# Router products in four column groups, moved fillers and last-tile products, and the last squares of the second norm in two halves

**Profile.** How to read it: one execution, slowest core, us unless ns; L and a number is a source line. 1 busy time by engine, 2 the same in 40 slices (tenths; PEclk the granted TensorE clock), 3 DMA queues, 4 the chain that set the end, 5 groups by cost and what they waited for, 6 DMA issues and landing times.

```text
span 889.6 us, 13643 instructions
## 1 busy us (share of the span) xinstructions
PE 876.1 (98%) x5554; PEld 500.4 (56%) x5554; DVE 463.6 (52%) x1014; ACT 207.8 (23%) x457; POOL 181.3 (20%) x164
## 2 busy tenths in 40 slices
PE   8999999999999989999999999999999999999998
PEld 5588875455665543333333333344688888866653
DVE  2764542457673356640941923548635542354756
ACT  2211213345554220010010010014201111543330
POOL 3212221000002036041041010033201303096000
PEclk9999999999999999999999999999999999999999
DMA  9945549224010749999999999971382101610002
GB/s 327 335 114 190 190 157 387 96 95 190 1 48 0 282 156 338 386 420 421 424 424 421 426 425 428 404 272 48 111 159 94 62 24 59 212 62 1 1 1 95
DMA packets 54831, 184.30 MB, mean 207 GB/s; under 512 B 15048, under 2 KB 15716, under 8 KB 48496
## 3 DMA queue, kind: packets, MB, share of 16 engines
q1 hardware_dynamic: 46368, 162.41, 48.6%
q0 software_dynamic: 4912, 14.18, 4.4%
q10 hardware_dynamic: 3488, 6.82, 2.0%
HBM read 168.70 MB, written 16.79 MB: 209 GB/s over the span
## 4 chain that ended last, share of the span: by engine, by line
PE 86%; DVE 4%; DMA 3%; POOL 2%; issue 2%; ACT 2%; SPq 0%; POOLq 0%; DVEq 0%; ACTq 0%
PE psum L1012 21%; PE psum L1216 16%; PE psum L1231 9%; PE psum L1114 6%; PE psum L916 5%; PE psum L1062 4%; PE psum L1039 4%; PE psum L1483 3%; PE psum L1368 2%; PE psum L1321 2%; PE psum L1076 2%; PE psum L1093 2%; PE psum L1430 2%; PE psum L1464 1%; PE psum L975 1%
## 5 line engine op out<-in xcount | busy, mean ns | idle before, releaser
L1216 PE MATMUL psum<-ring,buf_a 128*32 128x512 f32 x1296 | 165.9, 592 | 1.5 <-issue 1.5
L1216 PEld LDWEIGHTS psum<-ring,buf_a 128*32 128x32 f32 x1296 | 50.5, 110 | 95.4 <-issue 93.5
L2804 POOL DMA_INDIRECT buf_b<-xq_d,o_sb x48 | 53.2, 1109 | 159.3 <-DVE buf_a L2330 126.9
L2358 DVE TENSOR_TENSOR pT<-buf_d,psum 32x128 f32<-32x128 f32 x128 | 49.5, 387 | 67.6 <-PE psum L1216 65.9
L1231 PE MATMUL psum<-ring,s_buf 128*32 128x512 f32 x672 | 83.4, 592 | 0.0
L2735 POOL TENSOR_TENSOR qk_st<-qk_st,half 128x8 f32<-128x8 f32 x26 | 43.6, 1678 | 160.2 <-DVE qk_st L2424 74.4
L1012 PE MATMUL psum<-ring,buf_a 128*128 128x256 f32 x320 | 70.9, 380 | 0.0
L1978 DVE TENSOR_TENSOR s_buf<-s_buf,psum 128x512 f32<-128x512 f32 x52 | 35.3, 685 | 61.2 <-PE psum L1012 58.7
L1012 PE MATMUL psum<-ring,buf_b 128*128 128x256 f32 x288 | 64.8, 380 | 0.0
L1012 PEld LDWEIGHTS psum<-ring,buf_a 128*128 128x128 f32 x320 | 60.1, 190 | 8.2 <-issue 0.4
L1012 PEld LDWEIGHTS psum<-ring,buf_b 128*128 128x128 f32 x288 | 53.9, 190 | 7.5 <-issue 0.6
(11 more groups left out here) (336 smaller groups left out, 1324.1 us busy)
## 6 DMA issues: line engine op xcount, KB each, us to landing
ring<-in_moe_w_up SPq DMA_DIRECT2D x14, 2048.0 KB, 17.2
ring<-in_moe_w_down SPq DMA_DIRECT2D x14, 2048.0 KB, 16.6
ring<-in_moe_w_gate SPq DMA_DIRECT2D x13, 2048.0 KB, 14.5
ring<-in_w_in SPq DMA_DIRECT2D x7, 2048.0 KB, 14.7
ring<-in_w_ada SPq DMA_DIRECT2D x6, 2048.0 KB, 9.4
ring<-in_da_w_in SPq DMA_DIRECT2D x5, 2048.0 KB, 15.9
buf_c<-in_moe_w_gate SPq DMA_DIRECT2D x3, 2048.0 KB, 13.4
y_d<-ring POOLq DMA_DIRECT2D x1, 5632.0 KB, 22.1
```

The lines of the kernel that those rows point to most:

```text
L1216: last = mm(buf("mm", n)[rows, :], x_part[:, j, k, :], moe_weights(moe_load(q, m, r), KD)[:, k, :], start=(k == 0), stop=(k == KD - 1))
L2358: last = V.tensor_tensor(hid[s % 2][SUB * to:SUB * (to + 1), j * P:(j + 1) * P].rearrange("p (k a) -> p k a", k=FC), sg[s % 3][rows, colum ...
L2804: pool.indirect_dma_start(out=xg[:, s % 2, j * 256:(j + 1) * 256], out_offset=None, in_=xn_quarters, in_offset=bass.IndirectOffsetOnAxis(a ...
```

**Timings so far.**

| | before |
|---|---|
| time, median of 3 runs | 891.4 us (891.25 to 894.61) |
| profiled execution, its own time | 891.35 us |
| profiled execution, span | 889.6 us |
| TensorE busy | 876.1 us (98%) |
| VectorE busy | 463.6 us (52%) |
| ScalarE busy | 207.8 us (23%) |
| GpSimd busy | 181.3 us (20%) |
| DMA | 184.30 MB, mean 207 GB/s |
| granted TensorE clock, mean | 1.00 |

**Reference program.**

```python
SEQ, D_MODEL, N_GROUPS, EXPERTS_PER_GROUP, TOP_K_IN_GROUP = 512, 1024, 4, 4, 2
# first block
x = x + diff_attention(rmsnorm(x, norm_mix), ...)
x = x + hier_moe(rmsnorm(x, norm_ffn), w_group, b_group, w_router, b_router, w_gate, w_up, w_down)
# hier_moe: 4 group logits and 16 expert logits per token (20 columns);
# one group, two experts in it, weights by softmax;
# y = sum over the two of weight * (silu(h @ w_gate[e]) * (h @ w_up[e])) @ w_down[e]
# second block: cn = rmsnorm(ctx) * (1 + sc_c) + sh_c; vc = cn @ w_in[:, v part] (the "cv" products)
```

**Patch.** The router's weights are padded from 20 to 32 columns, and the product of contraction block k goes to column group k mod 4 of the array, so each group of 32 output partitions holds a partial sum of two blocks. The turn back to token rows is a product with `four_sum`, a 128x20 matrix that adds the four partial sums, instead of a transpose. The context's transposes and two of the `cv` pieces move ahead of the last tile's transposes, one behind them; then 5, 5 and 3 pieces follow where 3, 4 and 9 stood. The `last_T` products, their one-hot picks on VectorE and their copy on ScalarE move from the expert steps to directly behind the row numbers. The last tile's squares are summed in two halves of 512 columns, the first before the second half of the tile is added. `picks` becomes a view of the router's weight buffer.

```diff
@@ before, from line 169 @@
         todo += [("up", b), ("up", c), ("down", a)]
-        if q == 0:
-            todo.append(("last_T", 0))
         todo.append(("down", b))
@@ before, from line 302 @@
     lam = sb("lam", [P, 4])
-    w_rt = sb("w_rt", [P, KD, 20])
+    w_rt = sb("w_rt", [P, KD, 32])
+    four_sum = sb("four_sum", [P, 20])
     b_rt = sb("b_rt", [P, 20])
@@ before, from line 324 @@
     r_m = sb("r_m", [P, 6, TT])
-    picks = sb("picks", [P, 2, TT, EXPERTS])
+    picks = w_rt[:, 0:4, :].rearrange("p (c t) (h e) -> p c (t h) e", c=2, e=EXPERTS)
     sel_pad = sb("sel_pad", [P, 2 * TT + 1, EXPERTS])
@@ before, from line 357 @@
     sel = sel_pad[:, TT:2 * TT, :]
-    logit_T = pT[0:20, 0, :]
+    logit_T = pT[:, 0, :]
     last_pick = o_sb[:, 0:512]
@@ before, from line 493 @@
     book("sc", "cv")
+    for m in (2, 3):
+        book("tp", "cxT", m)
     for b in range(2):
         book("tp", "xT2_last", b)
-    for m in (2, 3):
-        book("tp", "cxT", m)
     book("mm", "router_T")
     book("mm", "g_x", 0)
     book("mm", "router")
     book("mm", "g_x", 1)
     book("mm", "places")
     book("mm", "ids")
+    book("mm", "last_T")
     for name, m in moe_steps():
         if name in ("gate", "up"):
             book("mm", name, m)
         elif name == "down":
             book("sc", "down", m)
-        elif name == "last_T":
-            book("mm", "last_T")
     for t in range(TT):
@@ before, from line 619 @@
     ms_ready = sem("ms_ready")
+    last_ssq_half = sem("last_ssq_half")
     rstd_ready = sem("rstd_ready")
@@ before, from line 1145 @@
-        pe.wait_ge(w_rt_ready, 1)
+        pe.wait_ge(w_rt_ready, 3)
         n_r = turn["mm", "router_T"]
         claim(pe, "mm", n_r)
-        def router_three(lo, hi):
-
-            for k in range(lo, hi):
-                drained(pe, "tp", turn["tp", "xT2", k])
-                mm(buf("mm", n_r)[0:20, 0:LAST], w_rt[:, k, :], xT2[:, k, 0:LAST], start=(k == 0), stop=(k == KD - 1))
+        def router_product(k, lo, hi):
+
+            group = slice(32 * (k % 4), 32 * (k % 4 + 1))
+            return mm(buf("mm", n_r)[group, lo:hi], w_rt[:, k, :], xT2[:, k, lo:hi], start=(k < 4), stop=(k >= 4))
@@ before, from line 1160 @@
-        router_three(0, 6)
+        for k in range(KD):
+            drained(pe, "tp", turn["tp", "xT2", k])
+            router_product(k, 0, LAST)
+        cx_transposes(2)
+        cx_transposes(3)
+        cv_products(0, 2)
         pe.wait_ge(xs2_ready, TT)
         for b in range(2):
             n = turn["tp", "xT2_last", b]
             claim(pe, "tp", n)
             transposes(n, [xs2_rows(TT - 1, k) for k in range(4 * b, 4 * b + 4)])
-        router_three(6, KD)
+        cv_products(2, 3)
         for k in range(KD):
             drained(pe, "tp", turn["tp", "xT2_last", k // 4])
-            last = mm(buf("mm", n_r)[0:20, LAST:SEQ], w_rt[:, k, :], xT2[:, k, LAST:SEQ], start=(k == 0), stop=(k == KD - 1))
+            last = router_product(k, LAST, SEQ)
         fill(last, "mm", n_r)
@@ before, from line 1177 @@
         for t in range(TT):
-            last = transpose(buf("mm", n)[:, t * 20:(t + 1) * 20], logit_T[:, t * P:(t + 1) * P], ident[0:20, 0:20])
+            last = mm(buf("mm", n)[:, t * 20:(t + 1) * 20], logit_T[:, t * P:(t + 1) * P], four_sum[:], start=True, stop=True)
         fill(last, "mm", n)
         gate_row(1)
-        cx_transposes(2)
-        cx_transposes(3)
-        cv_products(0, 3)
+        cv_products(3, 8)
         n = turn["mm", "places"]
@@ before, from line 1192 @@
-        cv_products(3, 7)
+        cv_products(8, 13)
         n = turn["mm", "ids"]
@@ before, from line 1200 @@
         fill(last, "mm", n)
-        cv_products(7, CT * KD)
+        cv_products(13, CT * KD)
+        n = turn["mm", "last_T"]
+        claim(pe, "mm", n)
+        for i in range(2 * TT):
+            c, t = i % 2, i // 2
+            pe.wait_ge(last_ready, i + 1)
+            last = mm(buf("mm", n)[:, t * P:(t + 1) * P], slot_pick[:, c * TT + t, :], ident[:],
+                      start=(c == 0), stop=(c == 1))
+        fill(last, "mm", n)
@@ before, from line 1242 @@
                 down(s)
-            elif name == "last_T":
-                n = turn["mm", "last_T"]
-                claim(pe, "mm", n)
-                for i in range(2 * TT):
-                    c, t = i % 2, i // 2
-                    pe.wait_ge(last_ready, i + 1)
-                    last = mm(buf("mm", n)[:, t * P:(t + 1) * P], slot_pick[:, c * TT + t, :], ident[:],
-                              start=(c == 0), stop=(c == 1))
-                fill(last, "mm", n)
@@ before, from line 1661 @@
-        norm2_squares(TT - 1)
+        t = TT - 1
+        for c in range(2):
+            drained(act, "mm", turn["mm", "w_out", 2 * t + c])
+            ins = S.activation(xs2[:, t, c * CH:(c + 1) * CH], x[:, t, c * CH:(c + 1) * CH], ACT.Square,
+                               accum_out=ssq[:, 0:1] if c == 0 else ssq[:, 4 + t:5 + t])
+            if c == 0:
+                ins.then_inc(last_ssq_half, 1)
+            else:
+                ins.then_inc(ssq_ready, 1)
+        cx_copies(2)
+        cx_copies(3)
         n = turn["tp", "xT2_last", 0]
         filled(act, "tp", n)
         drain(S.copy(xT2[:, 0:4, LAST:SEQ], buf("tp", n).rearrange("p (k n) -> p k n", k=4)), "tp", n)
         n = turn["mm", "router_T"]
         filled(act, "mm", n)
-        drain(S.copy(logit_T, buf("mm", n)[0:20, :]), "mm", n)
+        drain(S.copy(logit_T, buf("mm", n)), "mm", n)
@@ before, from line 1680 @@
         gate_row_copy(1)
-        cx_copies(2)
-        cx_copies(3)
         n = turn["sc", "cv"]
         filled(act, "sc", n)
         drain(S.copy(cv_kept, buf("sc", n)), "sc", n)
+        n = turn["mm", "last_T"]
+        filled(act, "mm", n)
+        drain(S.copy(last_pick, buf("mm", n)), "mm", n)
@@ before, from line 1711 @@
                 y_copy(s)
-            elif name == "last_T":
-                n = turn["mm", "last_T"]
-                filled(act, "mm", n)
-                drain(S.copy(last_pick, buf("mm", n)), "mm", n)
@@ before, from line 2101 @@
         link(V.tensor_scalar(quarter[:], quarter[:], 4.0 * NO_ROW, None, ALU.add))
-        V.tensor_tensor(w_rt[:], w_rt[:], gain2[:].unsqueeze(2).to_broadcast([P, KD, 20]), ALU.mult).then_inc(w_rt_ready, 1)
+        V.memset(w_rt[:, :, 20:32], 0.0).then_inc(w_rt_ready, 1)
+        V.tensor_reduce(four_sum[:], ident[:].rearrange("p (g c) -> p c g", g=4)[:, 0:20, :], AX.X, ALU.add).then_inc(w_rt_ready, 1)
+        V.tensor_tensor(w_rt[:, :, 0:20], w_rt[:, :, 0:20], gain2[:].unsqueeze(2).to_broadcast([P, KD, 20]),
+                        ALU.mult).then_inc(w_rt_ready, 1)
         dve.wait_ge(lam_exp, 1)
@@ before, from line 2164 @@
                     c = int(name[-1])
+                    if (m, c) == (TT - 1, 1):
+                        dve.wait_ge(last_ssq_half, 1)
+                        V.tensor_scalar(ms[:, 0:1], ssq[:, 0:1], 1.0 / D, EPS, ALU.mult, ALU.add)
                     n = turn["mm", "w_out", 2 * m + c]
@@ before, from line 2189 @@
-        norm2([TT - 1])
+        dve.wait_ge(ssq_ready, 4 + TT)
+        V.scalar_tensor_tensor(out=ms[:, 3 + TT:4 + TT], in0=ssq[:, 3 + TT:4 + TT], scalar=1.0 / D, in1=ms[:, 0:1],
+                               op0=ALU.mult, op1=ALU.add).then_inc(ms_ready, 1)
+        dve.wait_ge(rstd_ready, 4 + TT)
+        V.tensor_scalar(xs2[:, TT - 1, :], x[:, TT - 1, :], rstd[:, 3 + TT:4 + TT], None, ALU.mult).then_inc(xs2_ready, 1)
         n = turn["tp", "xT2_last", 1]
@@ before, from line 2271 @@
               "mm", n)
+        def last_picks():
+
+            link(V.tensor_scalar(slot_f[:], at_row, -1.0, float((SETS - 1) * P), ALU.mult, ALU.add))
+            for i in range(2 * TT):
+                c, t = i % 2, i // 2
+                j = c * TT + t
+                V.tensor_scalar(slot_pick[:, j, :], slots_iota, slot_f[:, j:j + 1], weight[:, c, t:t + 1],
+                                ALU.is_equal, ALU.mult).then_inc(last_ready, 1)
+
+        last_picks()
+
         def spill_places():
@@ before, from line 2302 @@
             V.tensor_copy(row_i[:], row_f[:]).then_inc(rows_ready, 1)
-
-        def last_picks():
-
-            link(V.tensor_scalar(slot_f[:], at_row, -1.0, float((SETS - 1) * P), ALU.mult, ALU.add))
-            for i in range(2 * TT):
-                c, t = i % 2, i // 2
-                j = c * TT + t
-                V.tensor_scalar(slot_pick[:, j, :], slots_iota, slot_f[:, j:j + 1], weight[:, c, t:t + 1],
-                                ALU.is_equal, ALU.mult).then_inc(last_ready, 1)
-
@@ before, from line 2348 @@
                 spill_places()
-                last_picks()
             elif name == "up":
```

**Forecast.** TensorE bounds the stretch, but not alone: the router's chain sets the experts' start. Gains of 0.45 + 2.05 = 2.5 us, less 0.65 given back to weight loads, make 1.85 us less: 889.5 us, range 887.6 to 891.4.

**Outcome.** Change in run time: +0.58%.

| | before | after |
|---|---|---|
| time, median | 891.55 us (7 runs, 891.25 to 894.61) | 897.32 us (7 runs, 896.57 to 898.41) |
| ratio to before | | 1.0058 (95% interval 1.0046 to 1.007) |
| profiled execution, its own time | 891.35 us | 897.62 us |
| profiled execution, span | 889.6 us | 895.9 us |
| TensorE busy | 876.1 us | 874.6 us |

The change makes the kernel 0.58% slower, about 5 to 6 us; the forecast was 1.9 us faster. TensorE is busy for slightly less time and the kernel takes longer: the loss is waiting, and a stretch at the lower clock.

What follows compares the result with a forecast made beforehand.

Steps and rivals of the forecast that it cites:

- The router's products in column groups: Router, last 128 tokens: 0.5 to 0.9 us instead of 1.91; step back to token rows about 0.5 us more; logits 1.3 us earlier.
- Part of it lost again to one more filler piece: Before the slot-number products: five pieces instead of four, 0.86 us each, so these start at about 320.1 instead of 320.55.
- Gathers and the first expert product come 0.45 us earlier.: Start of the expert stage: GpSimd's gathers and the first expert product, at 331.77 before, each come 0.45 us earlier.
- The last-tile product's 2.05 us leave the expert stage: Last-tile products at 380.49 move into TensorE's wait before 331.77, taking 2.05 us off; called the larger term.
- The weight stream gives back 0.65 of the 2.5 us: Expert weight loads: the full queue moves only about 0.45 us, spare time is 1.4 us, so 0.65 us is lost.
- The 1.4 us of spare time: One of the last down matrices: lands at 560.1, its product starts at 561.45, leaving 1.4 us.
- The rival, VectorE's picks delaying GpSimd's gathers: Behind the slot numbers: picks delay first gathers about 1 us, weight queue swallows the rest; 892 us, no separate chance given.

**Why the prediction was wrong.**

The main cause of the slowdown: the rearranged fillers end 5.7 us earlier, and with that they release a 2 MB weight load at 324.58 instead of 330.27 us, into the stretch in which GpSimd gathers the first expert set's rows. The gathers take up to 7.3 us instead of 3.0, the first expert product starts at 335.11 instead of 331.77, and in its 8.8 us of idle time TensorE's granted clock falls to 0.50 (1.2 GHz instead of 2.4). Holding that load until the gathers had landed took the changed kernel from 897.3 to 892.8 us; moving one such load into the same stretch of the kernel before, with nothing of the change, took that from 892.3 to 896.8 us.

- **The router's products in column groups, 0.5 to 0.9 us instead of 1.91, the step back to token rows 0.5 us longer, logits 1.3 us earlier.** Right: 0.64 us; 0.96 instead of 0.42 us; and 1.38 us earlier (308.93 instead of 310.31).
- **Part of it lost again to one more filler piece, row numbers 0.45 us earlier.** Right: 0.53 us. The price of a piece, 0.86 us, does not follow from the 3.64 us for four that it was said to come from (that is 0.91), but it is what the fifth piece added (4.50 us for five).
- **"Gathers and the first expert product come 0.45 us earlier."** This is the step that failed. The gathers were issued 0.53 us earlier, but their time to landing was taken, without a reason given, as in the kernel before, in which the DMA engines had little else to do from 324 to 330 (share 0.22). After the change that share is 0.81. The product came 3.34 us later. The kernel before and the diff together showed it: there SyncE waits 17.0 us for the last filler piece before it issues that load, and the change leaves three pieces instead of nine behind the row numbers.
- **The last-tile product's 2.05 us leave the expert stage.** Right: the first down step takes 20.60 instead of 22.72 us, and at their new place they end 8.8 us before the first expert product.
- **What idle time does to the clock** was not in the sum. With TensorE kept busy by repeated last-tile products and nothing else changed, the time was 894.4 instead of 897.3 us: about 2.9 us. The late start makes the other 2.3 us. The Trainium skill (TensorE: Matmul & The Clock Gate, "Part 1: The HAM clock gate") describes two levels, 1.2 GHz when the engine has been idle and 2.4 GHz when busy. The trace agrees: the granted clock is 1.00 up to 330, in the first 3.7 us of the idle time, and 0.50 from 332 to 340, and 76 matmuls instead of 100 fall into the 10 us from 336 on.
- **The weight stream gives back 0.65 of the 2.5 us.** The mechanism was right, the size was not. The 1.4 us of spare time were read from a down matrix (its product starts at 561.40; the row at 561.45 is SyncE's next issue, which changes little). The tight one is an up matrix 20 us earlier: in the kernel before it is issued at about 520.1 us, takes 20.4 us to land, and its product starts at 540.6, so there are 0.1 to 0.2 us to spare. With the load held and TensorE kept busy the kernel was 2.33 us ahead of the kernel before at 394 us and 0.28 us ahead at the last down step: 2.05 us given back, and 892.15 us against 892.3. Loading 4 MB less in both kernels kept the lead: 3.4 us between them instead of 0.15. So even without the late gathers and the idle time the change was level, and not 1.9 us faster.
- **The rival, VectorE's picks delaying GpSimd's gathers,** named the right victim and the wrong cause: GpSimd issued them 1.3 to 1.45 us apart as before, and with the picks in place and the load held they landed in 2.8 us (median). Its other half, that the weight queue swallows the rest and the time is 892 us, is what the kernel with the load held and TensorE kept busy showed.

What the halved squares bring by themselves was not tried. In the trace the last tile is scaled from 302.88 instead of 303.48, and its transposes start at 304.55 instead of 304.57, since TensorE is with its fillers until then.

**What to carry to other kernels.**

When a change moves filler work, look up who waits for its last instruction. A filler's end is often what releases a buffer, and so what starts a large transfer; check what small, urgent transfers are in flight then. Before a saved microsecond is booked ahead of a stage whose transfers run at the full rate, compare landing with use for every matrix of that stage and take the smallest distance: here it was under 0.2 us, and it, not TensorE, set what could be gained.

**What the runs showed of the hardware.**

- A 2 MB load beside the gathers (128 rows of 1 KB each) raised their median time to landing from 2.8 to 5.8 us in the changed kernel and to 5.4 in the kernel before with one load moved. By itself the load would take some 5 us, an estimate from the 424 GB/s that the kernel before moves from 400 to 500 us. The Trainium skill (DMA: Bandwidth & Descriptors, "Queues, rings and completion order") has each DMA engine take turns between its queues, packet by packet. By that rule a gather would not wait for the whole load. The trace does not agree: from 326 to 329, with the gathers issued at 324.57 and 325.91 under way, it shows packets of the load alone, and in the kernel before with one load moved none of the gathers' packets from 324 to 328, with the first gather issued at 324.00. The second gather's rows were turned at 331.90; the load, issued at 324.58, landed at 332.6. Why the gathers' packets came so late stays open.
- The clock fell after idle times of 4.8 us (refill held) and 4.87 us (one load moved in the kernel before), not only after the one of 8.8 us, and stayed at 1.00 with gaps of 1.3 to 1.7 us. The first 384 expert products, 41.41 us at the full clock behind a gap of 1.66 us, took 43.02 and 43.54 us after the two shorter idle times and 44.23 us after the long one: 1.6, 2.1 and 2.8 us more.
- In four column groups the router's 16 products of 384 columns took 1.50 us, where 12 of them had taken 4.05 us one after the other (an estimated 5.4 us for 16): a factor of 3.6. At 128 columns it was 3.0 (1.91 and 0.64 us).
